# Fetching an expert's gate and up matrix by one 1 MB transfer each, into two neighbouring buffers of the ring

## Chip, cores and metric

The kernel runs on 1 core of one Trainium2 chip. The metric is the device time of one execution in microseconds (us), as the median of several runs.

## What is computed

One decoder layer over 256 tokens of width 1024, all in float32: an input projection, a state-space branch and a differential attention branch, their gated sum and an output projection; then a mixture of experts; then a per-layer embedding (PLE) with a gate of its own. The change lies in the loads of the last two. The experts, cut to what matters:

```python
grp = jnp.argmax(logits_grp, axis=-1)                  # one of 4 groups for each token
top_vals, top_idx = lax.top_k(logits_sel, 2)           # two of its 8 experts
for n in range(N_GROUPS):
    w_n = jnp.where((grp == n)[:, None], w_local, 0.0)
    hg = jnp.einsum('td,edf->tef', t, w_g[n])          # 8 experts, 1024 x 256
    hu = jnp.einsum('td,edf->tef', t, w_u[n])          # 8 experts, 1024 x 256
    act = jax.nn.silu(hg) * hu * w_n[:, :, None]
    out = out + jnp.einsum('tef,efd->td', act, w_d[n]) # 8 experts, 256 x 1024
...
ple_gate = jax.nn.sigmoid(rms_norm(x, ple_norm_g) @ w_ple_gate)   # 1024 x 1024
x = x + ple_gate * (p @ w_ple)
```

## The kernel before

All large weights pass through one stream of *pieces* of 1 MB (128 partitions x 2048 float32). Pieces 0 to 33 (`N_PRE` = 34) belong to the projections, the branches and the embedding. Then come blocks of 24 pieces (`PER_BLOCK`), one block for each group of experts and, where a group has more than 128 tokens, a fifth; with these inputs there are four blocks, pieces 34 to 129. The last four pieces, 130 to 133, are the gate of the PLE. The tokens of all groups are gathered once ahead of the blocks (`gather`, into `hga`).

The order of the pieces of a block is the list `MOE` of `moe_order`: expert 0's two "g" pieces, then for each expert e the two "g" pieces of expert e + 1 and the "d" piece of expert e. A "g" piece is a half (h = 0 or 1) of the rows of both the gate and the up matrix, in its two halves of columns; the "d" piece is the down matrix.

Each piece goes through four engines, which run their own programs and meet at semaphores:

- SP (`load`, L401 to L406) waits until the ring buffer is free and issues two DMAs of 512 KB into `raw[:, i % NRAW]`; the ring has 8 buffers (`NRAW`), so piece i waits until piece i - 8 is used (`piece_used`).
- ACT (`split_hi`, L574 to L579) waits for both landings (`raw_in`) and for piece i - 4 to be used, as `whi` has 4 buffers (`NSPL`), and rounds the piece to `whi`.
- DVE (`split_lo`, L830 to L834) subtracts `whi` from `raw` into `wlo`. `wlo` lies at the same place as `raw`, so a ring buffer is free only when PE has used the piece.
- PE multiplies: 12 matmuls of 512 columns for a piece (`mm3`, L1341 to L1345, which multiplies high by high, high by low and low by high parts), and then signals `piece_used`.

ACT and DVE prepare piece i + 3 (`AHEAD`) while PE multiplies piece i. Between those pieces they also make the activation of each expert: after the second "g" piece of expert x ACT computes `sg` (L795) and DVE `ac`; PE transposes `ac` after the first "g" piece of expert x + 1 (L1685), ACT copies it to `ach` (L781), DVE makes `acl` (L872, `act_lo`), and the "d" piece of expert x needs both. In the program of DVE, `act_lo` of one expert stands behind `split_lo` of the first "g" piece that is three ahead.

The lines around the change:

```python
                if i >= NRAW:
                    sp.wait_ge(piece_used, b * PER_BLOCK + (i - NRAW + 1))
                for dst, src in halves(raw[:, i % NRAW, :]):
                    sp.dma_start(dst, src).then_inc(raw_in[i % NRAW], 16)
```

Of the kernel before, what the change touches and what calls it, by code (L numbers as in the profile page):

```python
# [16 lines left out]
F32 = mybir.dt.float32  # L17
# [3 lines left out]
ACT = mybir.ActivationFunctionType  # L21
# [30 lines left out]
NRAW = 8  # L52
NSPL = 4
LO_BY_POOL = (1,)
AHEAD = 3
PIECE = 2048
# [10 lines left out]
N_PRE = 34  # L67
PER_BLOCK = 3 * NE
# [12 lines left out]
def moe_order():  # L81

    order = [("g", 0, 0), ("g", 0, 1)]
    for e in range(NE):
        if e + 1 < NE:
            order += [("g", e + 1, 0), ("g", e + 1, 1)]
        order.append(("d", e, 0))
    return order


MOE = moe_order()


class Steps:
# [18 lines left out]
def build(nc, a, out):  # L113
    ctx = ExitStack()
    with ctx:
# [3 lines left out]
        def sem(name):  # L119
            return ctx.enter_context(nc.semaphore(name))  # L120
# [3 lines left out]
        raw = sb("raw", [P, NRAW, PIECE], stack=ring)  # L124
        ring.close()
        wlo = sb("wlo", [P, NRAW, PIECE], F32R)
        whi = sb("whi", [P, NSPL, PIECE], F32R)
# [123 lines left out]
        raw_in = [sem(f"raw_in{i}") for i in range(NRAW)]  # L251
        hi_done = sem("hi_done")
        lo_done = sem("lo_done")
        lo_pool = sem("lo_pool")
        piece_used = sem("piece_used")
# [101 lines left out]
        def cols(w, c0):  # L357

            return [w[h, :, :, c0:c0 + 512] for h in range(2)]
# [4 lines left out]
        pg_w = a["w_ple_gate"][0].rearrange("(p h c) n -> h p c n", h=2, c=4)  # L364
# [10 lines left out]

        pre += [half for pair in zip(cols(wo_w, 0), cols(wo_w, 512)) for half in pair] + [pl_w]
        assert len(pre) == N_PRE
        ple = cols(pg_w, 0) + cols(pg_w, 512)
        wg_e = a["w_exp_gate"][0].rearrange("n e (p h c) f -> (n e) h p (c f)", h=2, c=4)
        wu_e = a["w_exp_up"][0].rearrange("n e (p h c) f -> (n e) h p (c f)", h=2, c=4)  # L380
        wd_e = a["w_exp_down"][0].rearrange("n e (p c) d -> (n e) p (c d)", c=2)

        bg = a["b_gate"][0].rearrange("(r n) -> r n", n=P)
# [15 lines left out]
        @block.sync  # L399
        def _(sp):  # L400
            def load(i, halves, b=0):  # L401

                if i >= NRAW:
                    sp.wait_ge(piece_used, b * PER_BLOCK + (i - NRAW + 1))
                for dst, src in halves(raw[:, i % NRAW, :]):
                    sp.dma_start(dst, src).then_inc(raw_in[i % NRAW], 16)  # L406

            def plain(src):
                k = src.shape[1]

                def halves(slot):
                    d = slot.rearrange("p (c n) -> p c n", c=k)
                    return [(d[:, 0:k // 2], src[:, 0:k // 2]), (d[:, k // 2:], src[:, k // 2:])]
                return halves
            for t in range(T):
                sp.dma_start(xin[:, t], xd[:, t]).then_inc(x_in, 16)
            sp.dma_start(gains[:, 0, :], a["attn_norm_g"][0].rearrange("(p c) -> p c", c=KC)).then_inc(vec_in, 16)
            sp.dma_start(lamq[:], a["lam_qk"].rearrange("o m d -> o (m d)")).then_inc(vec_in, 16)
            for r0, src in SMALL[0:4]:
                sp.dma_start(smt[r0:r0 + src.shape[0], :], src).then_inc(small_in, 16)  # L420
            for n in range(N_PRE):
                load(n, plain(pre[n]))
                if n == 1:
                    sp.dma_start(pst[:], a["p"][0, 0].rearrange("(t p) d -> p t d", p=P)).then_inc(p_in, 16)
                    for i, nm in enumerate(("ssm_b_re", "ssm_b_im")):
                        sp.dma_start(bst[:, i], a[nm][0].rearrange("(j g) s h -> (g s) j h", g=2)).then_inc(bc_in, 16)
                    for i, nm in enumerate(("ssm_c_re", "ssm_c_im")):
                        for d in range(2):
                            sp.dma_start(cst[:, i, :, NST * d:NST * d + NST],
                                         a[nm][0].rearrange("(k g) h s -> (g h) k s", g=8)).then_inc(bc_in, 16)  # L430

            sp.wait_ge(o_full, HEADS)
            sp.dma_start(x1[:], xd).then_inc(xres_in, 16)

            def block_loads(b, group):
                for i, (kind, e, h) in enumerate(MOE):
                    ex = group * NE + e

                    def halves(slot):
                        d = slot.rearrange("p (w n) -> p w n", w=2)  # L440
                        if kind == "g":
                            return [(d[:, w], m[bass.ds(ex, 1), h].rearrange("a p n -> (a p) n"))
                                    for w, m in enumerate((wg_e, wu_e))]
                        s = wd_e[bass.ds(ex, 1)].rearrange("a p (w n) -> (a p) w n", w=2)
                        return [(d[:, w], s[:, w]) for w in range(2)]
                    load(N_PRE + i, halves, b)
            with sp.Fori(0, NG) as b:
                block_loads(b, b)

            sp.wait_ge(plan_done, 1)  # L450
            nb = sp.value_load(plan[0:1, 0:1], min_val=NG, max_val=NG + 1)
            gx = sp.value_load(plan[0:1, 1:2], min_val=0, max_val=NG - 1)
            with sp.If(nb > NG):
                block_loads(NG, gx)
            for j in range(4):
                load(N_PRE + j, plain(ple[j]), nb)
            for i in range(2):
                for t in range(T):

                    sp.wait_ge(o_ready, T * i + t + 1)  # L460
                    c = slice(512 * i, 512 * i + 512)
                    sp.dma_start(outd[:, t, c], x1[:, t, c]).then_inc(o_out, 16)
            sp.wait_ge(o_out, 2 * T * 16)
# [3 lines left out]
        def _(pool):  # L467
            g = nc.gpsimd
# [25 lines left out]
            def split_lo(i):  # L494

                pool.wait_ge(hi_done, i + 1)
                g.tensor_tensor(wlo[:, i % NRAW, :], raw[:, i % NRAW, :], whi[:, i % NSPL, :].bitcast(F32),
                                ALU.subtract).then_inc(lo_pool, 1)


# [69 lines left out]
        def _(act):  # L570
            e = nc.scalar
            st = Steps(act, act_step)

            def split_hi(i, b=0):  # L574

                act.wait_ge(raw_in[i % NRAW], b * (32 * PER_BLOCK // NRAW) + 32 * (i // NRAW + 1))
                if i >= NSPL:
                    act.wait_ge(piece_used, b * PER_BLOCK + (i - NSPL + 1))
                e.activation(whi[:, i % NSPL, :], raw[:, i % NRAW, :], ACT.Copy).then_inc(hi_done, 1)  # L579

            for r0, src in SMALL[4:]:
                act.dma_start(smt[r0:r0 + src.shape[0], :], src).then_inc(small_in, 16)
# [94 lines left out]
            for n in range(P_QKV, P_G):  # L677
# [6 lines left out]
                i = (n - P_QKV) // 2  # L684
# [9 lines left out]
            for j in range(HEADS + 3):  # L694
# [15 lines left out]
                if j < HEADS:  # L710
                    act.wait_ge(max_done, j + 1)
                    for m in range(2):
                        for qb, (k0, k1) in enumerate(((0, P), (P, 3 * P))):
                            i = 2 * m + qb
# [22 lines left out]
            for n in range(P_UP + 1, N_PRE):  # L737
                split_hi(n + AHEAD)
                if n in (P_AT + 2, P_WO):
                    i = 0 if n < P_WO else 1  # L740
# [36 lines left out]
            nb = act.value_load(plan[0:1, 0:1], min_val=NG, max_val=NG + 1)  # L777
            with act.Fori(0, nb) as b:
                def act_hi(x):
                    act.wait_ge(m_tp, b * NE + (x + 1))  # L780
                    e.activation(ach[:, x % 2], tp[:, 0:FF].rearrange("p (r n) -> p r n", r=2), ACT.Copy).then_inc(m_ach, 1)  # L781
                for i, (kind, x, h) in enumerate(MOE):
                    if kind == "g" and h == 1 and x >= 1:
# [42 lines left out]
        def _(dve):  # L826
            w = nc.vector
            st = Steps(dve, dve_step)

            def split_lo(i, b=0):  # L830

                dve.wait_ge(hi_done, b * PER_BLOCK + (i + 1))
                w.tensor_tensor(wlo[:, i % NRAW, :], raw[:, i % NRAW, :], whi[:, i % NSPL, :].bitcast(F32),  # L833
                                ALU.subtract).then_inc(lo_done, 1)  # L834

            dve.wait_ge(small_in, 160)
# [61 lines left out]
            for i in range(LEVELS):  # L898
                c, s = pw[:, 0, i, :], pw[:, 1, i, :]
# [57 lines left out]
            for r, bank in enumerate((ov, tp)):  # L957
                src = bank[:].rearrange("p (j g h) -> p j g h", j=ST, g=2)
                dst = cm[:, r].rearrange("p j (g h) -> p j g h", g=2)
# [90 lines left out]
            for k in range(5, max(YT_AT) + 1):  # L1050
                c = YT_AT[k] // 4 if YT_AT.get(k, 0) % 4 == 3 else None
# [80 lines left out]
            for n in range(P_UP + 1, N_PRE):  # L1132
# [14 lines left out]
                if n in (P_UP + 1, P_UP + 2):  # L1147
                    i = n - P_UP - 1
# [3 lines left out]
                if n in (P_AT + 2, P_WO):  # L1152
                    i = 0 if n < P_WO else 1
# [124 lines left out]
            nb = dve.value_load(plan[0:1, 0:1], min_val=NG, max_val=NG + 1)  # L1278
            with dve.Fori(0, nb) as b:
# [5 lines left out]
                def tokens_added(t, base, pair=1):  # L1285
                    dve.wait_ge(m_sc, base + (t + 1))
                    tt_(x1[:, t, :], x1[:, t, :], pj[:, pair, :], ALU.add).then_inc(m_add, 1)
                for i, (kind, x, h) in enumerate(MOE):
                    if kind == "g" and h == 1 and x >= 1:
# [48 lines left out]
        def _(pe):  # L1338
            m = nc.tensor
# [9 lines left out]
                return [t.rearrange("p (c n) -> p c n", c=4) for t in parts(i)]  # L1349

            def parts(i):
                return whi[:, i % NSPL, :], wlo[:, i % NRAW, :]

            def ready(i, b=0):
                if i in LO_BY_POOL:
# [127 lines left out]
            for n in range(P_QKV, P_G):  # L1483
# [5 lines left out]
                for t in range(T):  # L1489
# [3 lines left out]
                    k = 2 * (n - P_QKV) + t  # L1493
# [55 lines left out]
            for j in range(HEADS + 2):  # L1549
                n = P_G + j  # L1550
# [7 lines left out]
                else:  # L1558
                    i = j - (n > P_GLU)
# [24 lines left out]
            for n in range(P_WO, P_PLE):  # L1584
                G, h = G_WO + (n - P_WO) % 2, (n - P_WO) // 2
# [67 lines left out]
            nb = pe.value_load(plan[0:1, 0:1], min_val=NG, max_val=NG + 1)  # L1653
# [24 lines left out]
            with pe.Fori(0, nb) as b:  # L1678
                def act_transposes(x):
# [6 lines left out]
                    ins.then_inc(m_tp, 1)  # L1686
                for i, (kind, x, h) in enumerate(MOE):
                    ready(N_PRE + i, b)
# [84 lines left out]
```

## Time and profile before

| | |
|---|---|
| median of 3 runs | 685.13 us (684.49 to 685.44) |
| the profiled execution's own time | 685.01 us |
| its span, first to last instruction | 683.3 us |
| busy in the span: PE, DVE, ACT | 601.9, 576.3, 409.0 us |
| moved by DMA | 145.34 MB, mean 213 GB/s |
| mean granted clock of TensorE | 0.949 of full speed |

PE stands for TensorE, DVE for VectorE, ACT for ScalarE, SP for SyncE, whose only work here is to wait and to issue DMAs. The busy time of an engine is a share of the whole span, in which stages with different limits follow each other; the expert stage lies between about 353 and 643 us. Times in a row of a view are microseconds from the span's start.

### The profile page before, as it was taken

What the parts mean: (1) busy time and instruction counts of PE and PEld (TensorE: products, weight loads), DVE (VectorE), ACT (ScalarE), POOL (GpSimd) and SP (SyncE); (2) the same over time, 40 slices, a digit from 0 to 9 for tenths busy, and PEclk for the clock granted to TensorE, in tenths of its full rate; (3) what the DMA queues carried; (4) which work ended last, traced back from release to release, by engine and by line L of the source; (5) the groups of instructions that cost most, each with busy time, mean ns of one, the idle gap of its engine ahead of it and who ended that gap; (6) DMA issues with size and microseconds to landing.
All of it is one profiled execution on the core that took longest, in us unless ns stands there. A gap on an engine that the chain in (4) does not pass through costs nothing.

```text
span 683.3 us, 9293 instructions
## 1 busy us (share of the span) xinstructions
PE 601.9 (88%) x3095; PEld 493.1 (72%) x3095; DVE 576.3 (84%) x832; ACT 409.0 (60%) x629; POOL 147.7 (22%) x146
## 2 busy tenths in 40 slices
PE   2993875957799999999689999999999999999787
PEld 2872643634599989987578887788878887788665
DVE  4899999999997775576848998999899998999852
ACT  6451560622287776255347777877787778777641
POOL 6459697797401110000100000000000000000000
PEclk9997787989799999999689999999999999999999
DMA  9982131113044434655109999999999999999201
GB/s 228 342 304 63 61 123 62 62 63 122 15 156 135 129 124 151 230 188 172 61 1 305 354 369 356 329 339 347 380 336 325 354 370 353 302 349 376 109 1 61
DMA packets 56338, 145.34 MB, mean 213 GB/s; under 512 B 11089, under 2 KB 11442, under 8 KB 56306
## 3 DMA queue, kind: packets, MB, share of 16 engines
q1 hardware_dynamic: 55962, 144.75, 61.5%
q0 software_dynamic: 288, 0.17, 0.3%
q8 instruction: 17, 0.28, 0.2%
q14 instruction: 15, 0.12, 0.0%
q10 hardware_dynamic: 56, 0.01, 0.0%
HBM read 143.87 MB, written 1.05 MB: 212 GB/s over the span
## 4 chain that ended last, share of the span: by engine, by line
PE 59%; DVE 9%; issue 4%; ACT 3%; ACTq 0%; DVEq 0%
PE pj L1343 14%; PE pj L1345 14%; PE pj L1344 13%; PE sc L1343 4%; PE sc L1345 4%; PE sc L1344 4%; DVE wlo L833 2%; PE pj L1639 1%; PE tp L1685 1%; ACT whi L579 1%; DVE tt L872 1%; PE pj L1662 1%; PE pj L1663 1%; DVE xnl L872 1%; PE tp L1525 1%
## 5 line engine op out<-in xcount | busy, mean ns | idle before, releaser
L833 DVE TENSOR_TENSOR wlo<-raw,whi 128x2048 fp32r<-128x2048 f32 x133 | 309.0, 2334 | 32.9 <-ACT whi L579 32.1
L579 ACT ACTIVATE whi<-raw 128x2048 fp32r<-128x2048 f32 x134 | 256.2, 1916 | 45.5 <-PE pj L1345 28.8
L1343 PE MATMUL pj<-whi,hgh 128*128 128x512 f32 x256 | 104.1, 407 | 0.0
L1345 PE MATMUL pj<-whi,hgl 128*128 128x512 f32 x256 | 101.8, 397 | 0.0
L1344 PE MATMUL pj<-wlo,hgh 128*128 128x512 f32 x256 | 101.6, 397 | 0.0
L489 POOL TENSOR_SCALAR nrm<-nrm 128x16 f32<-128x16 f32 (+1 forms) x7 | 2.5, 359 | 400.8 <-ACT yl L588 395.7
L1343 PE MATMUL pj<-whi,ah 128*128 128x512 f32 x160 | 67.9, 424 | 3.6 <-DVE wlo L833 2.1
L1344 PE MATMUL pj<-wlo,ah 128*128 128x512 f32 x160 | 65.2, 407 | 0.0
L1345 PE MATMUL pj<-whi,al 128*128 128x512 f32 x160 | 65.0, 406 | 0.0
L1345 PEld LDWEIGHTS pj<-whi,hgl 128*128 128x128 f32 x256 | 48.6, 190 | 11.5
L1343 PEld LDWEIGHTS pj<-whi,hgh 128*128 128x128 f32 x256 | 48.9, 191 | 10.5 <-DVE hgl L872 0.5
L1344 PEld LDWEIGHTS pj<-wlo,hgh 128*128 128x128 f32 x256 | 48.7, 190 | 10.1
L1343 PE MATMUL sc<-whi,ach 128*128 128x512 f32 x128 | 51.1, 399 | 2.0 <-DVE acl L872 2.0
L1345 PE MATMUL sc<-whi,acl 128*128 128x512 f32 x128 | 50.5, 394 | 0.0
L1344 PE MATMUL sc<-wlo,ach 128*128 128x512 f32 x128 | 50.4, 394 | 0.0
L1343 PE MATMUL pj<-ah,whi 128*128 128x256 f32 x160 | 47.8, 299 | 2.4 <-DVE al L860 2.4
L1344 PE MATMUL pj<-al,whi 128*128 128x256 f32 x160 | 46.4, 290 | 0.0
L1345 PE MATMUL pj<-ah,wlo 128*128 128x256 f32 x160 | 46.3, 289 | 0.0
L1343 PEld LDWEIGHTS pj<-whi,ah 128*128 128x128 f32 x160 | 32.0, 200 | 15.2 <-issue 5.9
L1468 PE MATMUL ov<-so,cm 128*32 128x256 f32 x60 | 19.2, 451 | 26.6 <-DVE y L1038 22.4
L1345 PEld LDWEIGHTS pj<-whi,al 128*128 128x128 f32 x160 | 31.4, 196 | 7.5
L1344 PEld LDWEIGHTS pj<-wlo,ah 128*128 128x128 f32 x160 | 31.7, 198 | 6.5
(314 smaller groups left out, 1178.3 us busy)
## 6 DMA issues: line engine op xcount, KB each, us to landing
raw<-in_w_exp_gate_dram SPq DMA_DIRECT2D x64, 512.0 KB, 4.7
raw<-in_w_exp_up_dram SPq DMA_DIRECT2D x64, 512.0 KB, 6.2
raw<-in_w_exp_down_dram SPq DMA_DIRECT2D x64, 512.0 KB, 5.6
raw<-in_w_in_dram SPq DMA_DIRECT2D x44, 512.0 KB, 4.8
raw<-in_w_attn_up_dram SPq DMA_DIRECT2D x8, 512.0 KB, 4.7
raw<-in_w_out_dram SPq DMA_DIRECT2D x8, 512.0 KB, 4.5
raw<-in_w_ple_gate_dram SPq DMA_DIRECT2D x8, 512.0 KB, 5.8
raw<-in_w_ssm_up_dram SPq DMA_DIRECT2D x4, 512.0 KB, 4.4
```

The costliest lines, as they stand in the source:

```text
L579: e.activation(whi[:, i % NSPL, :], raw[:, i % NRAW, :], ACT.Copy).then_inc(hi_done, 1)
L833: w.tensor_tensor(wlo[:, i % NRAW, :], raw[:, i % NRAW, :], whi[:, i % NSPL, :].bitcast(F32), ALU.subtract).then_inc(lo_done, 1)
L872: return w.tensor_tensor(o, x, z, op)
L1343: m.matmul(o, lh, rh, start=start, stop=False, skip_group_check=True)
L1344: m.matmul(o, lh, rl, start=False, stop=False, skip_group_check=True)
L1345: return m.matmul(o, ll, rh, start=False, stop=stop, skip_group_check=True)
L1468: ins = m.matmul(ov[q:q + 32, 0:S], cm[:, r, j, :], states[:, r * S:r * S + S], start=(r == 0), stop=(r == 1), skip_group_check=True)
L1525: ins = m.transpose(tp[:, q * P:q * P + P], ww[:, q * P:q * P + P], ident[:])
L1639: ins = m.matmul(gather_bank(c)[:, q], by_chunk(part)[:, t, c], pma[:, t, SLOTS // 2 * q:SLOTS // 2 * q + SLOTS // 2], start=(t == 0 and p ...
L1662: m.matmul(o, pT[:, t * P:t * P + P], yh[:, 512 * q:512 * q + 512], start=True, stop=False)
L1663: ins = m.matmul(o, pT[:, t * P:t * P + P], yl[:, 512 * q:512 * q + 512], start=False, stop=True)
L1685: ins = m.transpose(tp[:, r * P:r * P + P], ac[:, x % 2, r::2], ident[:])
```

## The change

Three things. The two DMAs for a "g" piece become two for a pair of them (h = 0 and h = 1): the whole gate matrix of an expert by one of 1 MB, whose rows of 8 KB per partition go half into the one buffer and half into the next, and the up matrix likewise. Both are issued when the second buffer of the pair is free, and both count on the semaphore of the pair's first buffer; ACT waits for it ahead of the first half and for no landing ahead of the second (`paired`). The four pieces of the PLE's gate are fetched in the same way as two pairs. And the ring is turned by `FIRST` = 6 buffers, so that piece 34 lies in buffer 0 and no pair runs over the ring's end; the counts to wait for are worked out by `landings` and `per_block`. The tokens stay gathered at once, as they are before. ACT's order of instructions, DVE's, PE's and GpSimd's stay.

```diff
+FIRST = (NRAW - N_PRE % NRAW) % NRAW
+def slot(i):
+    return (i + FIRST) % NRAW
+def paired(i):
+    return i >= N_PRE and MOE[(i - N_PRE) % PER_BLOCK][0] == "g" and MOE[(i - N_PRE) % PER_BLOCK][2] == 1
+def landings(i):
+    return 16 * 2 * sum(slot(k) == slot(i) and not paired(k) for k in range(i))
+def per_block(i):
+    return 16 * 2 * sum(slot(k) == slot(i) and not paired(k) for k in range(N_PRE, N_PRE + PER_BLOCK))
...
-        wg_e = a["w_exp_gate"][0].rearrange("n e (p h c) f -> (n e) h p (c f)", h=2, c=4)
-        wu_e = a["w_exp_up"][0].rearrange("n e (p h c) f -> (n e) h p (c f)", h=2, c=4)
+        wg_e = a["w_exp_gate"][0].rearrange("n e (p h c) f -> (n e) p h (c f)", h=2, c=4)
+        wu_e = a["w_exp_up"][0].rearrange("n e (p h c) f -> (n e) p h (c f)", h=2, c=4)
...
-                for dst, src in halves(raw[:, i % NRAW, :]):
-                    sp.dma_start(dst, src).then_inc(raw_in[i % NRAW], 16)
+                for dst, src in halves(raw[:, slot(i), :]):
+                    sp.dma_start(dst, src).then_inc(raw_in[slot(i)], 16)
...
+                    if kind == "g":
+                        if h == 0:
+                            k = N_PRE + i
+                            sp.wait_ge(piece_used, b * PER_BLOCK + (k + 1 - NRAW + 1))
+                            for w, m in enumerate((wg_e, wu_e)):
+                                sp.dma_start(raw[:, slot(k):slot(k) + 2, PIECE // 2 * w:PIECE // 2 * (w + 1)],
+                                             m[bass.ds(ex, 1)].rearrange("a p h n -> (a p) h n"))\
+                                    .then_inc(raw_in[slot(k)], 16)
+                        continue
...
-                        if kind == "g":
-                            return [(d[:, w], m[bass.ds(ex, 1), h].rearrange("a p n -> (a p) n"))
-                                    for w, m in enumerate((wg_e, wu_e))]
...
-            for j in range(4):
-                load(N_PRE + j, plain(ple[j]), nb)
+            for j in (0, 2):
+                k = N_PRE + j
+                sp.wait_ge(piece_used, nb * PER_BLOCK + (k + 1 - NRAW + 1))
+                for h in range(2):
+                    sp.dma_start(raw[:, slot(k) + h, :].rearrange("p (c n) -> p c n", c=4),
+                                 pg_w[h, :, :, 256 * j:256 * j + 512]).then_inc(raw_in[slot(k)], 16)
...
-                act.wait_ge(raw_in[i % NRAW], b * (32 * PER_BLOCK // NRAW) + 32 * (i // NRAW + 1))
+                if not paired(i):
+                    act.wait_ge(raw_in[slot(i)], b * per_block(i) + (landings(i) + 32))
```

All other places that had `i % NRAW` as a buffer's number have `slot(i)`.

How the change moves instructions, on SP, inside a block: an expert's two "g" pieces and the "d" piece behind them. Before:

```order
L406 ISA [waits piece_used]
L406 DMA raw<-in_w_exp_gate_dram 128x1024
L406 DMA raw<-in_w_exp_up_dram 128x1024
L404 REGISTER_ALU
L406 ISA [waits piece_used]
L406 DMA raw<-in_w_exp_gate_dram 128x1024
L406 DMA raw<-in_w_exp_up_dram 128x1024
L404 REGISTER_ALU
L406 DMA raw<-in_w_exp_down_dram 128x1024 [waits piece_used]
L406 DMA raw<-in_w_exp_down_dram 128x1024
```

And in the changed kernel, the same place:

```order
L464 ISA [waits piece_used]
L464 DMA raw<-in_w_exp_gate_dram 128x2x1024
L464 DMA raw<-in_w_exp_up_dram 128x2x1024
L424 REGISTER_ALU
L426 DMA raw<-in_w_exp_down_dram 128x1024 [waits piece_used]
L426 ISA
L426 DMA raw<-in_w_exp_down_dram 128x1024
```

Three waits and six DMAs became two waits and four DMAs; the wait of the first "g" piece is gone, and its bytes stand behind that of the second.

On ACT, inside a block, the roundings of three pieces, "g" (h = 0), "g" (h = 1) and "d", with the copy of the activation between them. Before:

```order
L578 REGISTER_ALU [waits raw_in0]
L579 ACTIVATE whi<-raw 128x2048 [waits piece_used]
L792 REGISTER_ALU
L795 ACTIVATE sg<-pj,wc 128x256 [waits piece_used]
L579 ACTIVATE whi<-raw 128x2048 [waits piece_used,raw_in1]
```

And in the changed kernel, the same place:

```order
L610 REGISTER_ALU
L611 ACTIVATE whi<-raw 128x2048 [waits piece_used]
L824 REGISTER_ALU
L827 ACTIVATE sg<-pj,wc 128x256 [waits piece_used]
L608 REGISTER_ALU
L611 ACTIVATE whi<-raw 128x2048 [waits piece_used,raw_in7]
```

The first rounding shown is that of a piece with h = 1: it waits for no landing any more. The last is a "d" piece, whose wait stays, on another buffer's semaphore.

## Rows read from the trace of the kernel before

**Rows 1.** The page: the span, and busy time, share and count of PE.

```profile
span 683.3 us, 9293 instructions
PE 601.9 (88%) x3095; PEld 493.1 (72%) x3095; DVE 576.3 (84%) x832; ACT 409.0 (60%) x629; POOL 147.7 (22%) x146
```

**Rows 2.** The page: the chain that ended last, by engine.

```profile
PE 59%; DVE 9%; issue 4%; ACT 3%; ACTq 0%; DVEq 0%
```

**Rows 3.** Window, block 2: us; busy by engine; clock; DMA share; GB/s.

```profile
425.50:498.00 72.50, 71.86 (x320) 58.24 (x319) 68.05 (x58) 56.07 (x48) 0.00 (x0) 1.00 0.97 351
```

**Rows 4.** Waits of ACT in 353 to 644 us: total, times, longest.

```profile
ACT ach L781 <- PE tp L1685: 32.0, 32, 1.1
ACT whi L579 <- PE sc L1345: 14.8, 24, 1.2
```

**Rows 5.** Timeline of SP, first block: start, duration, DMAs issued.

```profile
377.18 0.33 SPq L406 DMA_DIRECT2D raw<-in_w_exp_gate_dram  x1
379.96 0.33 SPq L406 DMA_DIRECT2D raw<-in_w_exp_gate_dram  x1
380.39 0.38 SPq L406 DMA_DIRECT2D raw<-in_w_exp_up_dram  x1
382.62 0.81 SPq L406 DMA_DIRECT2D raw<-in_w_exp_down_dram  x2
```

**Rows 6.** Timeline of ACT: it rounds the first and the last piece of rows 5.

```profile
388.43 1.92 ACT L579 ACTIVATE whi<-raw 128x2048 fp32r<-128x2048 f32 x1 [0.50 <-PE sc L1345]
394.62 1.91 ACT L579 ACTIVATE whi<-raw 128x2048 fp32r<-128x2048 f32 x1
```

**Rows 7.** Timelines of DVE and of PE behind the first of them.

```profile
388.14 4.54 DVE L833 TENSOR_TENSOR wlo<-raw,whi 128x2048 fp32r<-128x2048 f32 x2
392.60 0.42 DVE L872 TENSOR_TENSOR acl<-tp,ach 128x256 fp32r<-128x256 f32 x1
394.05 0.40 PE L1343 MATMUL sc<-whi,ach 128*128 128x512 f32 x1
```

**Rows 8.** Tile `raw`, landings of pieces issued at 311, 377, 380, 440, 443.8, 542.

```profile
DMA to landing us min/median/max: 3.9/4.4/4.8
...
DMA to landing us min/median/max: 5.1/5.7/6.4
...
DMA to landing us min/median/max: 5.1/6.0/6.9
...
DMA to landing us min/median/max: 4.0/4.6/5.2
...
DMA to landing us min/median/max: 3.7/4.2/4.7
...
DMA to landing us min/median/max: 5.0/5.9/6.7
```

**Rows 9.** Windows of four experts and of the last of them, columns as in rows 3.

```profile
371.40:405.80 34.40, 34.40 (x154) 28.08 (x153) 32.43 (x28) 25.55 (x21) 0.00 (x0) 1.00 0.99 354
397.20:405.80 8.60, 8.60 (x40) 7.02 (x39) 8.36 (x8) 6.38 (x6) 0.00 (x0) 1.00 1.01 389
```

**Rows 10.** Timelines of SP and ACT, the last of the 16 pairs.

```profile
614.53 0.33 SPq L406 DMA_DIRECT2D raw<-in_w_exp_gate_dram  x1
...
623.00 1.92 ACT L579 ACTIVATE whi<-raw 128x2048 fp32r<-128x2048 f32 x1 [0.51 <-PE sc L1345]
```

**Rows 11.** Timeline of SP ahead of the blocks, and the landing of `x1` alone.

```profile
277.07 0.82 SPq L406 DMA_DIRECT2D raw<-in_w_ple_dram  x2
277.94 0.43 SPq L433 DMA_DIRECT2D x<-in_x_dram  x1
...
DMA to landing us min/median/max: 8.8/8.8/8.8
```

**Rows 12.** Timelines of SP and ACT for the PLE gate's first pair.

```profile
625.79 0.88 SPq L406 DMA_DIRECT2D raw<-in_w_ple_gate_dram  x2
634.91 1.91 ACT L579 ACTIVATE whi<-raw 128x2048 fp32r<-128x2048 f32 x1
```

More of the change, by code:

```diff
@@ L377, in build @@
         assert len(pre) == N_PRE
-        ple = cols(pg_w, 0) + cols(pg_w, 512)
-        wg_e = a["w_exp_gate"][0].rearrange("n e (p h c) f -> (n e) h p (c f)", h=2, c=4)
-        wu_e = a["w_exp_up"][0].rearrange("n e (p h c) f -> (n e) h p (c f)", h=2, c=4)
+        wg_e = a["w_exp_gate"][0].rearrange("n e (p h c) f -> (n e) p h (c f)", h=2, c=4)
+        wu_e = a["w_exp_up"][0].rearrange("n e (p h c) f -> (n e) p h (c f)", h=2, c=4)
         wd_e = a["w_exp_down"][0].rearrange("n e (p c) d -> (n e) p (c d)", c=2)
@@ L496, in split_lo @@
                 pool.wait_ge(hi_done, i + 1)
-                g.tensor_tensor(wlo[:, i % NRAW, :], raw[:, i % NRAW, :], whi[:, i % NSPL, :].bitcast(F32),
+                g.tensor_tensor(wlo[:, slot(i), :], raw[:, slot(i), :], whi[:, i % NSPL, :].bitcast(F32),
                                 ALU.subtract).then_inc(lo_pool, 1)
@@ L574, in split_hi @@
             def split_hi(i, b=0):
-                act.wait_ge(raw_in[i % NRAW], b * (32 * PER_BLOCK // NRAW) + 32 * (i // NRAW + 1))
+                if not paired(i):
+                    act.wait_ge(raw_in[slot(i)], b * per_block(i) + (landings(i) + 32))
                 if i >= NSPL:
                     act.wait_ge(piece_used, b * PER_BLOCK + (i - NSPL + 1))
-                e.activation(whi[:, i % NSPL, :], raw[:, i % NRAW, :], ACT.Copy).then_inc(hi_done, 1)
+                e.activation(whi[:, i % NSPL, :], raw[:, slot(i), :], ACT.Copy).then_inc(hi_done, 1)
             for r0, src in SMALL[4:]:
@@ L832, in split_lo @@
                 dve.wait_ge(hi_done, b * PER_BLOCK + (i + 1))
-                w.tensor_tensor(wlo[:, i % NRAW, :], raw[:, i % NRAW, :], whi[:, i % NSPL, :].bitcast(F32),
+                w.tensor_tensor(wlo[:, slot(i), :], raw[:, slot(i), :], whi[:, i % NSPL, :].bitcast(F32),
                                 ALU.subtract).then_inc(lo_done, 1)
@@ L1351, in parts @@
             def parts(i):
-                return whi[:, i % NSPL, :], wlo[:, i % NRAW, :]
+                return whi[:, i % NSPL, :], wlo[:, slot(i), :]
             def ready(i, b=0):
```

## The prediction

> **What bounds the kernel now.** I read the page first: of the 683.3 us of the span, TensorE (PE) is busy 601.9 [rows 1], and the chain of work that ended last is PE for 59% of it, with DVE next at 9% [rows 2]. The change edits only the loads of expert pieces and of the last four pieces, so I cut the trace at the four blocks of the expert stage. Block 2 takes 72.5 us, PE is busy 71.9 of them at full clock, and the 16 DMA engines are busy too: share 0.97 [rows 3]; the other three blocks read alike. PE is the bound and DMA is just behind it. Which of the two waits is told by the view of waits: in the whole stage ACT, the only engine that waits for a landing, waits for PE and never for a DMA [rows 4]. Whatever the change does to transfers shows in the time only if a landing becomes so late that ACT, then DVE, then PE miss their turn. So the question is how much later than now a landing may come, and how much later it will.
>
> **What is removed and added.** Per block the SP engine issues 16 gate and up DMAs of 1 MB for 32 of 512 KB; one issue takes 0.33 us and SP otherwise waits, so this is worth 0 and hidden by its waits for `piece_used`. The turn of the ring changes addresses alone: 0. ACT drops a wait that was always met: 0. The bytes are the same. In the kernel before, a DMA lays 4 KB per partition into one buffer; now each row of 8 KB still lands in two buffers in pieces of 4 KB, so I expect packets of the same size, and bound the gain in transfer below. What remains is one moved step: both DMAs of a pair wait until the second buffer is free. The first half (h=0) is asked for one piece later than before, and it counts as landed only with the second half. Queued behind that wait on SP is only the down piece, which was to be asked for after the same release anyway.
>
> **How late a pair may land.** Take expert 5 of the first block. Its first half was asked for at 377.18, its second at 379.96, and the down piece that follows at 382.62 [rows 5]. ACT starts on the first half at 388.43, having waited for PE to free its own buffer [rows 6]. The new pair is asked for at 379.96, so it may take 388.43 - 379.96 = 8.47 us without anybody noticing. Behind ACT, DVE has no pause: it subtracts until 392.68 (388.14 + 4.54), then makes `acl` until 393.02, and PE takes that at 394.05 [rows 7]. That is 1.03 us of cover. PE itself stops only for a pair that takes more than **9.50 us**. I read the interval from request to ACT's start in this way for all pairs of the stage. It is the same, 8.5 us, for experts 4 to 7 of each block, 16 pairs; the last of them is asked for at 614.53 and taken at 623.00, again 8.47 [rows 10]. For the other experts it is longer, as the turn of a block lies in it. Only the 16 are tight.
>
> **How late it will land.** (a) Alone on the queue, a piece's second DMA lands 4.8 us after its issue, 5.2 after the first one's, issued 0.42 earlier [rows 8]. A pair has 1.05 MB more; at the best rate of the steady stretch, 389 GB/s, that is 2.7 us [rows 9]. Together **7.9 us**, the lower bound. (b) In the steady stretch the first half now takes 6.4 + 0.43 = 6.8 us, the second 6.9 + 0.43 = 7.3 [rows 8]: 1.6 us more than alone, so some 1.6 us of work lies in the engines when a first half is asked for. Held back by 379.96 - 377.18 = 2.78 us, the engines run dry for 2.78 - 1.6 = 1.2 us, and all behind shifts by that: the pair lands 7.3 + 1.2 = **8.5 us** after its issue, when ACT is ready, a full microsecond before PE would miss it. At the tight part's start in the second block the queue is emptier (5.2 + 0.43 = 5.6 us for a first half, so 0.4 of work and 2.4 us run dry), and the second half takes 4.7 + 0.43 = 5.1: 7.5 for the first pair [rows 8]. The lost 2.4 us are not made up while DMA is full, so a later pair of such a block, whose second half takes up to 6.7 + 0.43 = 7.1 now, can come to 9.5 [rows 8]. (c) The nearest row to a pair on an empty queue is a 1 MB piece with the 1 MB of `x1` right behind it: from 277.07 to 277.94 + 8.8 = 286.7, **9.65 us** [rows 11]. That is the upper bound. I take (b), since it is read at the very place, and set 0.1 us against the last tight pair of each block, where (b) comes to the edge: 0.4 us in all, between 0 and the 2.4 us that (c) gives at all 16 pairs.
>
> **The rest.** The down piece is asked for at the same time as before, behind a pair instead of its second half; with 2.7 us of its own behind a pair that lands at 388.4 it is there at 391.2, and ACT comes for it at 394.62 [rows 6]. The first eight expert pieces are fetched while the stage before still runs, and lie ready: 0. The last four pieces, the PLE gate, become two pairs: the first is asked for at 625.79 and ACT takes it at 634.91, 9.1 us later, so 0 [rows 12].
>
> Sum: 0 + 0.4 us on the profiled execution's own 685.01 us, which is 1.7 over its span and 0.1 under the median of the three runs. Against the median I say **685.5 us**.
>
> **A rule that speaks against the change.** Over four steady experts the engines moved 354 GB/s at a share of 0.99, and 389 in the last of them [rows 9], while PE asks for 3.146 MB each 8.6 us, 366 GB/s; the queue grows a little in a block and is relieved at its turn. The Trainium skill, "DMA: Bandwidth & Descriptors", section "Where 436 GB/s comes from", says that for loads from HBM the memory's side limits a core to about 358 GB/s. By that rule an expert takes 8.79 us, 0.19 over PE's pace, and the sum would be 16 x 0.19 = 3.0 us more; the mean agrees with it, the best window does not.
>
> **Rivals.** *DMA becomes the bound of the tight part (slower).* Mechanism: the engines run dry at each block's start, have no spare to make it up, and pairs of experts 4 to 7 land past 9.5 us. Then PE moves at DMA's pace: 3.146 MB at 354 GB/s is 8.89 us instead of 8.60, 16 x 0.29 = 4.6 us. By (c) instead it is 16 x (9.65 - 9.50) = 2.4 us. So 687.5 to 689.7. It decides from a landing of 9.5 us on; for it speaks the share of 1, against it that the first pairs have a microsecond to spare, and that each stop of PE gives the queue time. *Faster.* Longer rows and fewer completions could make the engines quicker; but the row that would have to shrink, an ACT wait for a DMA, isn't there, so at most the 0.6 us per block go in which PE is not busy [rows 3]: 2.4 us, 682.7. *The merge doesn't happen in the engines* (packets stay 4 KB, same rate): that is the case I forecast; if packets become 8 KB, (a) holds and the time is still 685.1.
>
> **Numbers.** No change (within 0.2%, 1.4 us, about what a measurement of this kernel can tell): 0.56. Pairs late: 0.38, of it 0.23 with DMA as the bound and 0.15 by (c). Faster: 0.06. The range takes in my forecast and the rival's two prices: 684.2 to 690.2.
>
> **What would show it.** Right: the first pair, asked for near 288.6 on an idle queue, lands 7.9 us later; pairs of experts 4 to 7 land 8 to 9.5 us after issue; ACT gets a few waits for DMA on `raw` of under a microsecond; PE's waits in the stage stay as they are, and blocks stay at 72.4 us. Wrong: PE waits for `acl` or `wlo` at the down pieces of the tight experts, blocks 2 to 4 grow by 1 us or more, and DMA's share stays near 1 while GB/s falls. If pairs land past 9.5 us although the queue was empty, the step that failed is (a); if only late in a block, it is (b).

## The result, and the profile after

The changed kernel takes 689.14 us as the median of five runs (687.41 to 689.77), the kernel before 685.13 (684.49 to 685.47). The ratio is 1.0053, with a 95% interval of 1.0038 to 1.0069: slower by some 4 us. (Of one version below, e11, half of the runs fell in a slower state; its ratio is that of the others.) The profiled execution took 689.14 us itself, for a span of 687.4. From the page of the changed kernel come the span, the busy times, the chain by engine (as [rows 1, 2]), and the issues of the experts' DMAs (count, KB each, median us to landing):

```profile
span 687.4 us, 9133 instructions
...
PE 599.0 (87%) x3095; PEld 490.0 (71%) x3095; DVE 576.4 (84%) x832; ACT 409.0 (60%) x629; POOL 147.7 (21%) x146
...
PE 52%; DVE 8%; DMA 6%; issue 5%; ACT 4%; SPq 0%; ACTq 0%; DVEq 0%
...
raw<-in_w_exp_gate_dram SPq DMA_DIRECT2D x32, 1024.0 KB, 6.4
raw<-in_w_exp_up_dram SPq DMA_DIRECT2D x32, 1024.0 KB, 8.3
raw<-in_w_exp_down_dram SPq DMA_DIRECT2D x64, 512.0 KB, 7.6
```

The busy times have hardly moved. The chain has: before, no DMA stood in it; now DMA is 6% of it. The changed kernel has its blocks at these windows (block 2 before is [rows 3], columns as there):

```profile
353.20:425.70 72.50, 72.00 (x318) 58.82 (x317) 63.86 (x54) 53.93 (x45) 0.00 (x0) 0.98 0.83 306
425.70:499.00 73.30, 72.10 (x320) 58.14 (x319) 68.23 (x58) 57.08 (x48) 0.00 (x0) 1.00 0.94 347
499.00:574.20 75.20, 72.10 (x320) 58.10 (x319) 68.09 (x58) 55.96 (x48) 0.00 (x0) 1.00 0.92 337
574.20:648.10 73.90, 71.96 (x319) 57.98 (x318) 67.86 (x58) 55.10 (x47) 0.00 (x0) 1.00 0.87 319
```

PE's work in a block is what it was, 72 us at a granted clock of 0.98 to 1.00. Against 72.5 us before, the blocks grew by 0, 0.8, 2.7 and 1.4 us, 4.9 in all. DMA's share is lower than before, not higher: block 2 fell from 0.97 and 351 GB/s [rows 3] to 0.94 and 347. The waits of ACT and of PE in the stage (353 to 649 us; total, times, longest) name what PE stopped for:

```profile
ACT whi L611 <- DMA raw<-in_w_exp_up_dram: 18.8, 14, 3.2
ACT whi L611 <- PE sc L1377: 10.2, 14, 1.6
```

```profile
PE sc L1375 <- DVE acl L904: 6.2, 6, 1.6
```

The first row answers to [rows 4], where there was none of its kind. The row of PE was this before, half a microsecond ahead of the last down piece of each block, which stays:

```profile
PE sc L1343 <- DVE acl L872: 2.0, 4, 0.5
```

So 4.2 of the 4.9 us are PE waiting longer for `acl`. The rows of PE's timeline with these waits in brackets, but for the last, which is the usual half microsecond at the end of block 4:

```profile
424.33 0.50 PE L1375 MATMUL sc<-whi,ach 128*128 128x512 f32 x1 [0.50 <-DVE acl L904]
...
497.50 0.50 PE L1375 MATMUL sc<-whi,ach 128*128 128x512 f32 x1 [0.96 <-DVE acl L904]
...
550.26 0.48 PE L1375 MATMUL sc<-whi,ach 128*128 128x512 f32 x1 [1.61 <-DVE acl L904]
...
572.66 0.51 PE L1375 MATMUL sc<-whi,ach 128*128 128x512 f32 x1 [1.33 <-DVE acl L904]
...
625.13 0.47 PE L1375 MATMUL sc<-whi,ach 128*128 128x512 f32 x1 [1.30 <-DVE acl L904]
```

The waits at 550.26 and 625.13 stand inside blocks 3 and 4 and are wholly new, 2.9 us. Those at 424.33, 497.50 and 572.66 are at the end of blocks 1 to 3, where 0.5 us was usual: 0.46 and 0.83 us of the last two are new.

Follow the largest back through the chain, in the timelines of SP, ACT and DVE of the changed kernel. It belongs to the pair of expert 6 in block 3:

```profile
534.42 0.55 SPq L464 DMA_DIRECT2D raw<-in_w_exp_gate_dram  x1
535.07 0.56 SPq L464 DMA_DIRECT2D raw<-in_w_exp_up_dram  x1
537.08 1.66 SPq L426 DMA_DIRECT2D raw<-in_w_exp_down_dram  x2
```

```profile
545.54 1.92 ACT L611 ACTIVATE whi<-raw 128x2048 fp32r<-128x2048 f32 x1 [3.15 <-DMA raw<-in_w_exp_up_dram]
```

```profile
547.49 2.29 DVE L865 TENSOR_TENSOR wlo<-raw,whi 128x2048 fp32r<-128x2048 f32 x1 [2.10 <-ACT whi L611]
549.70 0.42 DVE L904 TENSOR_TENSOR acl<-tp,ach 128x256 fp32r<-128x256 f32 x1
```

ACT starts 545.54 - 534.42 = 11.12 us after the request. The prediction let PE stop past 9.50, and 11.12 - 9.50 = 1.62, for the 1.61 that PE waits at 550.26.

The wait at 572.66 has another kind of pair behind it: that of expert 0 of block 4, requested at 556.28 while block 3 still runs. ACT starts on it 10.54 us after the request:

```profile
566.82 1.92 ACT L611 ACTIVATE whi<-raw 128x2048 fp32r<-128x2048 f32 x1 [1.44 <-DMA raw<-in_w_exp_up_dram]
```

The first pair of block 3, taken 10.13 us after its request, answers in the same way for the 0.46 us at 497.50. From both, 10.54 - 0.83 and 10.13 - 0.46, PE stops for longer than usual once ACT starts on a block's first pair some 9.7 us after the request. That edge is only 0.2 us looser than the 9.50 of the pairs that the prediction called tight.

How long a pair takes, from the issue of its first DMA to the last landing of both, is read from the view of tile `raw`. Its landing line is there for the first pair, issued at 288.9 with nothing else under way, and for the pair at 534.42:

```profile
DMA to landing us min/median/max: 5.3/6.2/7.1
...
DMA to landing us min/median/max: 6.9/8.6/10.4
```

The second DMA is issued some 0.7 us behind the first, so the first pair took 7.9 us (288.86 to 296.73) and the late one 10.4 + 0.65 = 11.0. For experts 4 to 7, the tight ones, this table holds every pair of the change in its three profiled executions (two of them below, as e10 and e12), and of the version e8, told below:

| us from request to landing, experts 4, 5, 6, 7 | block 1 | block 2 | block 3 | block 4 |
|---|---|---|---|---|
| the change | 7.7 8.5 8.6 8.3 | 9.3 9.2 8.9 9.0 | 7.8 8.3 11.0 10.4 | 7.8 8.1 10.7 9.7 |
| the change, e10 | 7.8 8.5 10.3 9.3 | 7.7 8.0 9.6 9.3 | 7.9 7.7 7.9 7.8 | 7.7 7.8 8.0 8.2 |
| the change, e12 | 7.9 8.6 10.6 9.8 | 7.8 7.9 7.8 8.0 | 7.9 7.8 8.3 10.7 | 7.8 7.8 7.8 8.8 |
| e8, down piece by 1 MB too | 7.8 8.5 8.1 7.9 | 7.7 7.8 7.7 7.8 | 7.8 7.8 7.8 7.7 | 7.8 7.8 7.8 7.8 |

Many pairs take 7.7 to 8.5 us, as if nothing were in their way; most of the others take 9 to 11, often several in a row, and the place changes from one execution to the next. The first pairs of blocks 2, 3 and 4 took 9.2, 10.0 and 10.4 us in the change, 10.4, 8.3 and 7.8 in e10, 10.5, 8.7 and 10.4 in e12, and 9.0, 8.0 and 7.8 in e8.

At its end the kernel gave some of the loss back. After the last blocks PE pauses for 3.2 us in both kernels (3.16 before, 3.14 after), and then makes eight matmuls. Windows around them, before and after, columns as in [rows 3]:

```profile
646.00:650.90 4.90, 3.24 (x8) 2.34 (x8) 3.42 (x4) 0.00 (x0) 0.00 (x0) 0.68 0.00 0
```

```profile
651.00:655.30 4.30, 2.27 (x8) 1.35 (x8) 3.47 (x4) 0.00 (x0) 0.00 (x0) 1.00 0.00 0
```

The granted clock was 0.68 before, so partly the lower level of 1.2 GHz, and 1.00 (2.4 GHz) after; first to last matmul took 3.05 and 1.87 us, 1.2 less. So the span's 4.1 us are 4.9 of the blocks, 0.2 at their start, 1.2 back at the end, and 0.2 of small shifts. The 1.2 are no merit of the change: e1, e8 and the kernel before also have single runs 1 to 3 us under their medians.

### The profile page after: what moved, and what is told of

Its sections match the earlier page's. It is cut to its first block, busy times and chain, and to the rows that moved or that the text cites. A ratio compares the mean times of both kernels' runs of the same rounds, so it can differ in the third digit from the quotient of the medians.

```text
span 687.4 us, 9133 instructions
## 1 busy us (share of the span) xinstructions
PE 599.0 (87%) x3095; PEld 490.0 (71%) x3095; DVE 576.4 (84%) x832; ACT 409.0 (60%) x629; POOL 147.7 (21%) x146
## 4 chain that ended last, share of the span: by engine, by line
PE 52%; DVE 8%; DMA 6%; issue 5%; ACT 4%; SPq 0%; ACTq 0%; DVEq 0%
PE pj L1375 12%; PE pj L1377 12%; PE pj L1376 12%; DMA raw<-in_w_exp_up_dram 6%; PE sc L1375 4%; PE sc L1377 3%; PE sc L1376 3%; ACT whi L611 2%; PE pj L1671 1%; DVE wlo L865 1%; PE tp L1717 1%; DVE tt L904 1%; PE tp L1557 1%; DVE xnl L904 1%; ACT L611 1%
## 5 line engine op out<-in xcount | busy, mean ns | idle before, releaser
L1375 PEld LDWEIGHTS pj<-whi,hgh 128*128 128x128 f32 x256 | 48.9, 191 | 10.5 <-DVE hgl L904 0.5
```

What stands on the lines that cost most here:

```text
L1375: m.matmul(o, lh, rh, start=start, stop=False, skip_group_check=True)
```

## The experiments

The theory after the result: a pair is asked for one piece later, and its first half must wait for the second half's bytes; together this leaves 9.50 us from the request until PE stops, and some transfers take longer. Rivals: the bytes simply come too slowly (DMA is the bound); the longer DMAs, or what they do to the down piece, are at fault; the loss lies outside the tight experts.

**e1 and e2: late request alone, and with the joint landing, both in the old small DMAs.** Edit against the change, in e1 (each half of the pair counts on the semaphore of its own buffer):

```diff
-    return i >= N_PRE and MOE[(i - N_PRE) % PER_BLOCK][0] == "g" and MOE[(i - N_PRE) % PER_BLOCK][2] == 1
+    return False
...
-                            for w, m in enumerate((wg_e, wu_e)):
-                                sp.dma_start(raw[:, slot(k):slot(k) + 2, PIECE // 2 * w:PIECE // 2 * (w + 1)],
-                                             m[bass.ds(ex, 1)].rearrange("a p h n -> (a p) h n"))\
-                                    .then_inc(raw_in[slot(k)], 16)
+                            for hh in range(2):
+                                for w, m in enumerate((wg_e, wu_e)):
+                                    sp.dma_start(raw[:, slot(k) + hh, PIECE // 2 * w:PIECE // 2 * (w + 1)],
+                                                 m[bass.ds(ex, 1), :, hh].rearrange("a p n -> (a p) n"))\
+                                        .then_inc(raw_in[slot(k) + hh], 16)
```

The PLE's pairs are split likewise. e2 adds a wait on ACT for the second half ahead of the first:

```diff
+                if i >= N_PRE and MOE[(i - N_PRE) % PER_BLOCK][::2] == ("g", 0):
+                    act.wait_ge(raw_in[slot(i + 1)], b * per_block(i + 1) + (landings(i + 1) + 32))
```

> The changed kernel with the pair still asked for late (when its second buffer is free), but by four DMAs of 512 KB, and each half with its own landing. Theory 1 (lead: what costs is that the first half is asked for 2.8 us later and counts as landed only 2.7 us of transfer later; together they eat the lead of some 4.5 us that kept the scatter of landings from ACT): half of the lead is back, so 685.1 to 686.5 us, at most a few short ACT waits for a DMA. Theory 2 (size: transfers of 1 MB make the engines stall, lateness alone does nothing): 685.1 us. If this stays at 689, the late request alone is the cause and the joint landing is innocent.

> As the run before, but ACT waits for all four DMAs of the pair ahead of the first half: the changed kernel's timing of requests and landings without any 1 MB transfer. Theory 1: as slow as the change, 687.5 to 690 us, ACT waits for DMA of 10 to 20 us in all. Theory 2: 685 to 686 us.

Measured: e1 685.38 us, ratio 0.9998 (0.9985 to 1.0012), no different from before. e2 701.29 us, 1.0247 (1.0221 to 1.0273), 16.9 us slower and far above the 687.5 to 690 expected. ACT's waits for the gate and up DMAs in 353 to 649 us, of e1 and of e2:

```profile
ACT whi L614 <- DMA raw<-in_w_exp_up_dram: 11.4, 12, 1.4
```

```profile
ACT whi L615 <- DMA raw<-in_w_exp_up_dram: 43.2, 22, 3.3
```

In e1 ACT waits for an up DMA twelve times, but its latest start on a tight piece is 9.45 us after the request, inside the 9.50, and PE's waits for `acl` are as before:

```profile
PE sc L1378 <- DVE acl L907: 1.9, 4, 0.5
```

So the late request costs nothing alone. With the joint landing it costs far more in small DMAs than in the change's large ones: a pair alone takes 9.0 us (288.62 to 297.6), as its fourth DMA is issued 1.45 us behind its first, and mostly 10 to 11 us in the steady stretch. So the 1 MB transfers are not what makes the change slow: with its timing kept they cost less than the small ones.

**e9: the joint landing alone.** Against the kernel before, ACT waits for both halves, each still asked for at its own time:

```diff
+                if i >= N_PRE and MOE[(i - N_PRE) % PER_BLOCK][::2] == ("g", 0):
+                    act.wait_ge(raw_in[(i + 1) % NRAW], b * (32 * PER_BLOCK // NRAW) + 32 * ((i + 1) // NRAW + 1))
```

> The kernel before, with its requests and its DMAs of 512 KB as they are, but ACT waits for the landings of both halves ahead of the first. A first half then needs the second's landing within 8.5 us of its request; alone that is 5.2 us, in the steady stretch 6.9 to 7.4. The lead lost is that of joint counting alone. If only both losses together cost, as theory 1 has it after the first four runs: 685 to 686.5 us. If joint counting by itself is the cause: several us slower, towards the 701 us of the late and joint form.

Measured: 684.97 us, 0.9998 (0.9988 to 1.0008), and no ACT wait for a DMA. Late alone 0, joint alone 0, both together 16.9 us in small DMAs and 4 in large ones: only the sum of the two crosses the edge.

**e3 and e4: where it costs.** The pairing is kept for experts 4 to 7 only (e3, with the PLE's gate loaded as before), or for experts 0 to 3 and the PLE only (e4); the others go through the old `load`:

```diff
     return i >= N_PRE and MOE[(i - N_PRE) % PER_BLOCK][0] == "g" and MOE[(i - N_PRE) % PER_BLOCK][2] == 1 \
+        and MOE[(i - N_PRE) % PER_BLOCK][1] >= 4
```

> Only experts 4 to 7 of each block are fetched as pairs of 1 MB; experts 0 to 3 and the PLE gate are fetched as in the kernel before. Theory 1 with the tight places as the prediction had them: all or nearly all of the loss stays, 687.5 to 689.5 us. If the loss comes from the queue that the pairs at the turn of a block build up, half of it or more goes: 686 to 687.

> The complement: only experts 0 to 3 of each block and the PLE gate as pairs. Theory 1: their interval of 9.3 us or more covers them, 685.1 to 686 us. Theory 2: half of the 1 MB transfers remain, so about half of the loss, 687 us.

Measured: e3 688.71 us, 1.0049 (1.0031 to 1.0067), the change's whole loss; e4 685.1 us, 1.0006 (0.9997 to 1.0015). So the pairing of experts 4 to 7 is enough for the loss, and without it the rest costs nothing. It doesn't follow that only these pairs stop PE in the change, where two of the new waits belong to the first pair of a block. In e3's profile the first tight pair of each block takes 7.8 to 7.9 us and those that stop PE 10.2 to 10.8, all at experts 6 and 7. In e4's profile one wait of PE is longer than usual, 1.37 us at 642.59 in place of 0.5; behind it ACT starts on the first pair of the PLE's gate 10.7 us after its request.

**e5 and e6: less load.** Of each down matrix only half is fetched (e5 the change, e6 the kernel before); ACT rounds that half twice and DVE's input is changed to fit (not shown), so ACT, DVE and PE have the same work. Both versions leave out the second half of the down matrices from the result.

```diff
-                        return [(d[:, w], s[:, w]) for w in range(2)]
+                        return [(d[:, 0, 0:512], s[:, 0, 0:512]), (d[:, 0, 512:1024], s[:, 0, 512:1024])]
```

> The changed kernel with only the first half of each down matrix fetched (512 KB in place of 1 MB; ACT rounds that half twice, DVE subtracts whi from itself, all instructions keep their size; the experts' output is not computed from the second half). PE asks for 305 GB/s in place of 366. If the queue's lack of spare room is what turns a late request into a late landing, pairs land near the 7.9 us of an idle queue and the loss is gone: 684.5 to 685.5 us, hardly an ACT wait for a DMA. If single slow landings of a pair by itself cause it, whatever the load, it stays at 687 or more.

> The same halved down matrix in the kernel before, as control. Its time should not move, since nothing there waits for a DMA: 684.5 to 685.5 us. If it is faster than 685, the run before this one has to be read against it.

Measured: e5 684.86 us, 0.9995 (0.9983 to 1.0007), e6 684.92, 0.9995 (0.9982 to 1.0008). In e5 the loss is gone, ACT never waits for a DMA, and all tight pairs land in 7.7 to 8.1 us. So it takes load to make these pairs late; this does not yet tell a lack of rate from scatter in the landings.

**e7 and e8: the down piece by one 1 MB DMA as well,** in the kernel before (e7) and in the change (e8). Same bytes, in rows of 8 KB:

```diff
-                        s = wd_e[bass.ds(ex, 1)].rearrange("a p (w n) -> (a p) w n", w=2)
-                        return [(d[:, w], s[:, w]) for w in range(2)]
+                        return [(slot, wd_e[bass.ds(ex, 1)].rearrange("a p n -> (a p) n"))]
```

> The kernel before, with each down piece fetched by one DMA of 1 MB into its one buffer in place of two of 512 KB: the transfer size by itself, with no late request and no joint landing. Nothing waits for a DMA, so the time stays: 684.5 to 685.7 us. If larger transfers serve the queue better, as the comparison of the change with the late and joint form suggests, pieces land earlier in the steady stretch.

> The changed kernel with each down piece fetched by one DMA of 1 MB as well. Its pairs are late and jointly counted as in the change, but the queue has fewer DMAs. If the form of a transfer decides how soon the queue is through, as the 701 us of four DMAs of 512 KB against the change's 689 suggest, pairs land sooner and part of the loss goes: 686 to 688.5 us. If only the pair's own form matters, it stays at 688 to 690.

Measured: e7 684.98 us, 0.9998 (0.9987 to 1.0009); e8 684.83 us, 0.9993 (0.9983 to 1.0003): the loss of the change is gone, with every byte of it fetched, which is more than either expectation had. The wait of ACT for a DMA in e8, and its windows of four experts in block 1 and in block 4 (the former answers to [rows 9]; same columns):

```profile
ACT whi L615 <- DMA raw<-in_w_exp_up_dram: 0.7, 1, 0.7
```

```profile
371.40:405.80 34.40, 34.40 (x153) 28.09 (x152) 32.43 (x28) 25.54 (x21) 0.00 (x0) 1.00 0.91 353
592.00:626.50 34.50, 34.50 (x154) 28.02 (x153) 32.80 (x27) 25.63 (x22) 0.00 (x0) 1.00 0.97 380
```

The same 353 GB/s as before at a share of 0.91 instead of 0.99, and in block 4 380 GB/s over four experts with PE never stopping. In this form the engines can carry the stage's bytes at PE's pace; that the change's own form can is shown by e10 below. e8 is not faster than before either, since PE is the bound in both. The Trainium skill, "DMA: Bandwidth & Descriptors", section "Where 436 GB/s comes from", puts the memory's side at about 358 GB/s for a core; the 380 of this window lie above it, and the measurement decides: that limit does not explain the loss.

**e10: the change once more,** in the set of runs with e8.

> The changed kernel itself once more, for a second profile. The loss should be 3 to 5 us again. If a particular place (the pair of expert 6 in blocks 3 and 4 of the first profile) were slow by itself, the stops of PE would be there again; if they come from the scatter of landings at tight places, they stand at others of the 16 tight pairs.

Measured: 686.41 us (683.18 to 690.3), 1.0026 (1.0005 to 1.0047). The loss is there but smaller, and its profile has it elsewhere: the stops of PE beyond the usual ones lie in block 1 and at its end. The rows of PE with its waits, of e10:

```profile
402.73 0.47 PE L1375 MATMUL sc<-whi,ach 128*128 128x512 f32 x1 [0.92 <-DVE acl L904]
...
425.08 0.50 PE L1375 MATMUL sc<-whi,ach 128*128 128x512 f32 x1 [1.30 <-DVE acl L904]
```

The pair of expert 6 took 10.3 us there, and ACT starts 0.1 after a landing: 10.4 - 9.50 = 0.9, for 0.92 measured. The second stop, 0.8 us beyond the usual 0.5, is again that of a first pair: block 2's took 10.4 us.

Two windows of four experts in which PE never stopped, block 2 of the change's first profile and block 4 of e10, the same kernel:

```profile
444.00:478.50 34.50, 34.50 (x153) 27.85 (x152) 32.71 (x28) 25.58 (x20) 0.00 (x0) 1.00 0.94 348
```

```profile
592.00:626.50 34.50, 34.50 (x154) 28.05 (x153) 32.81 (x28) 25.57 (x20) 0.00 (x0) 1.00 0.99 365
```

By the table, tight pairs took 8.9 to 9.3 us in the first and 7.7 to 8.2 in the second, where more bytes passed at a higher share. So the changed kernel's own DMAs can keep PE's pace with time to spare, and a share near 1 doesn't make a pair late.

**e11 and e12: what cures in e8, long rows or fewer DMAs?** e11 keeps two DMAs of 512 KB for the down piece, but each of 64 partitions with rows of 8 KB. e12 is the change as a control.

```diff
-                        s = wd_e[bass.ds(ex, 1)].rearrange("a p (w n) -> (a p) w n", w=2)
-                        return [(d[:, w], s[:, w]) for w in range(2)]
+                        s = wd_e[bass.ds(ex, 1)].rearrange("a p n -> (a p) n")
+                        return [(slot[0:64], s[0:64]), (slot[64:128], s[64:128])]
```

> The changed kernel with each down piece fetched by two DMAs of 512 KB as in the change, but cut by partitions (64 each, rows of 8 KB that lie together in both memories) in place of by columns (128 partitions, rows of 4 KB). The run with one down DMA of 1 MB had lost the whole loss; it had both longer packets and one DMA fewer. If the length of the packets did it: 684.5 to 685.5 us, pairs land 7.7 to 8.5 us after issue. If the number of DMAs did it: 686 to 690 us, pairs up to 10 us.

> The changed kernel on the same chip as the run before, as its control: 686 to 690 us, with single runs from 683 to 690 as in its second profile.

Measured: e11 753.75 us (741.29 to 774.58), ratio 1.0845 (1.0827 to 1.0864), some 58 us slower, which no theory had expected; e12 687.90 us, 1.0057 (1.0038 to 1.0076). The waits of ACT in e11, and its window of four experts in block 1:

```profile
ACT whi L611 <- DMA raw<-in_w_exp_up_dram: 73.4, 18, 9.7
...
ACT whi L611 <- DMA raw<-in_w_exp_down_dram: 4.6, 7, 3.0
```

```profile
371.40:405.80 34.40, 32.37 (x137) 25.83 (x135) 27.72 (x22) 22.17 (x18) 0.00 (x0) 0.95 1.00 292
```

Here DMA really is the bound: share 1.00, and 292 GB/s. The form with two DMAs of 64 partitions has a cost of its own, so the question that e11 was to settle stays open. What it does give is the picture of DMA as the bound: pairs of blocks 2 to 4 land after 8 to 19 us, and PE stops in every one of these blocks.

A ring with more buffers, which would leave the pairs more lead, wasn't tried.

## Where the prediction was right, and where it was wrong

**The forecast** was 685.5 us and no change. Measured was 689.14: inside the stated range of 684.2 to 690.2, but where the text had put its rival, pairs late at 687.5 to 689.7. In its sum, 0.4 us stood for what became 4.9 in the blocks; the 1.2 that came back at the end was not in it and is no effect of the change.

**Right: what bounds the kernel, and the edge.** PE is the bound, only a late landing can cost, and the edge of 9.50 us past the request holds to within the table's rounding of 0.1 us for late pairs of experts 6 and 7: landings after 11.0, 10.7, 10.3, 10.6 and 10.7 us (the last two in e12), with ACT's start 0.1 us behind, gave stops of 1.61, 1.30, 0.92, 1.21 and 1.30. That the pairing of these 16 pairs is what costs was right (e3, e4).

**Wrong: that only the 16 are tight.** The prediction took the other experts' intervals to be long. The first pair of blocks 2, 3 and 4 has 9.0 us until ACT is ready for it (8.96 in e10's blocks 3 and 4), only half a microsecond more than a tight one, and its edge lies near 9.7. Such pairs gave 0.46 and 0.83 us of PE's 4.2 new ones in the change, 0.8 in e10 and 0.9 in e12, some third of all new stops in the three executions.

**Right: step (a).** The first pair took 7.9 us on an idle queue, as worked out. The PLE's pairs, the turned ring and SP's issues cost nothing that shows in the medians: e4 is 1.0006, though one PLE pair held PE by 0.9 us in its profiled execution. One issue of 1 MB takes 0.55 us on SP where 512 KB took 0.33 [rows 5], which a sum of 0 hid rightly, SP being idle otherwise.

**Wrong: step (b), the landings in the steady stretch, which is the step that decided.** It read a share near 1 as engines that are full, moved every landing on by the 1.2 us that they run dry, and let the delay grow smoothly to 8.5 and 9.5 us; then it priced the last pair of each block at 0.1 us. The runs show something else. In e10's block 4 four experts passed at a share of 0.99 and 365 GB/s, and their pairs landed in 7.7 to 8.2 us, also late in the block, where (b) had 8.5 to 9.5. So a share near 1 was no measure of how late a pair lands, and no delay had to grow. What was missing is scatter. Some of the pairs take 9 to 11 us, several in a row and at places that change. Before, the first half had 2.78 us more time and did not wait for the second's bytes, so such landings had room; e1, with the late request alone, has late landings too, in twelve waits of ACT of at most 1.4 us. After, 7.8 us of transfer against 9.50 leave 1.7, and they come through. Step (b) took each latency from a single pair of DMAs, and gave the distance to the edge no spread.

**Wrong: (c) as an upper bound.** 9.65 us was the nearest row to a pair on an idle queue, but it bounds nothing for a pair behind others, which took up to 11.1 (expert 3's in block 2).

**The rival** had the right place and the right sign, and its price of 4.6 us is near the 4.9. Its mechanism was only half right. "DMA becomes the bound" would have meant a share near 1 with PE at the engines' pace and the last pairs of every block stopping PE. Measured are new stops of 1.61, 1.30, 0.83 and 0.46 us and many tight pairs without any, at a share of 0.83 to 0.94 in the blocks. It is lateness of single pairs, not a steady lack of rate; e11 shows what the latter looks like. The limit of about 358 GB/s that the Trainium skill has ("DMA: Bandwidth & Descriptors", section "Where 436 GB/s comes from") would have added 3.0 us to the sum: the total would have come nearer to 689, for a reason that the 380 GB/s of e8 and the 365 of e10 exclude.

**The signs named for wrong** were waits of PE for `acl` at the tight experts, blocks 2 to 4 longer by 1 us or more, and falling GB/s. The waits came, in blocks 3 and 4 with that growth (block 2: 0.8). The share of the blocks fell by 0.02 to 0.06 instead of staying.

**Still open.** What makes a pair late: it needs load (in e5 no tight pair was late) and comes with the 512 KB DMAs of 4 KB rows between the pairs (in e8 ACT waits for a landing once), but whether the rows' length or the number of DMAs matters is unsettled, as e11 changed the partitions as well. That the three sets of runs of the change lie at +3.6, +1.8 and +3.9 us (685 times 0.0053, 0.0026 and 0.0057) fits scatter in its landings, but isn't shown to come from it. e8 ran beside e10, so on that chip the loss that it cures is 1.8 us, not 4, and its landings are known from one execution.

## What to carry to other kernels

Judge a change to a prefetch by its distance to the edge: time from request to use, plus the cover behind the user, less the time a landing takes, with the scatter of landings under load (here 7.7 to 11 us for the same 2 MB) and not their best or median. Merging two transfers moves both the request (to the later buffer) and the use (to the later landing); each was free alone and the two together cost 4 us. Look for the tight places at the turn of a loop as well as in its middle. A DMA share near 1 does not tell that landings are late: this kernel had pairs on time at 0.99 and late ones at 0.94. And where PE is the bound, the best version of a prefetch equals the kernel before.

## What the runs showed of the hardware that I had not expected

- Two DMAs of 64 partitions with 8 KB rows are far worse than one of 128: the rate over four experts of block 1 fell to 292 GB/s at a share of 1.00, from 353 at 0.91 in e8, and the median packet of 8 KB, the size of a down piece's row, took 611 ns against 309 in e8. That the two forms differ by the partitions alone isn't shown, as the number of DMAs differs too.
- 2 MB on an idle queue land after 7.9 us as two DMAs of 1 MB and 9.0 as four of 512 KB.
- The clock after a pause of 3.2 us of PE was 0.68 in one execution and 1.00 in another, for 1.2 us. At the start of the expert stage the same is seen: windows 353 to 358 us of the kernel before and of e1, columns as in [rows 3]:

```profile
353.00:358.00 5.00, 5.00 (x19) 4.04 (x18) 2.65 (x3) 3.18 (x2) 0.00 (x0) 0.66 0.00 0
```

```profile
353.00:358.00 5.00, 3.64 (x19) 3.13 (x20) 1.80 (x4) 4.34 (x4) 0.00 (x0) 1.00 0.00 0
```

Nineteen matmuls, nearly the same ones (e1 begins them 1.6 us later), take 5.00 us busy or 3.64. This scatter of about a microsecond comes with and without the change, and is larger than several of the effects looked for here, which is why they were read from waits and windows rather than from single times.
